# Fourier folds in two halves, bias rows of two gates in four buffers, and an earlier first gate chunk

**Profile.** The page is one execution under the profiler, slowest core; times in us unless marked ns, Lnnn a source line. Parts: engine busy times, 40 slices in busy tenths (PEclk is TensorE's granted clock), DMA queues, the critical chain, the costliest instruction groups (busy, mean ns, idle before and its releaser), DMA issues.

```text
span 963.2 us, 18217 instructions; the slowest of 8 cores (954.3 to 963.2 us)
## 1 busy us (share of the span) xinstructions
PE 880.2 (91%) x6487; PEld 444.6 (46%) x6487; DVE 334.2 (35%) x561; ACT 458.8 (48%) x697; POOL 185.9 (19%) x206
## 2 busy tenths in 40 slices
PE   1756988799899999999899999999999999999997
PEld 1323443465555555555544444444444444444443
DVE  0234675853233455555554312121111112111112
ACT  3036674798899999999644311111111111111111
POOL 3222321100000033323334111002332000000333
PEclk9967999789999999999999999999999999999999
DMA  8984820096580452222473998949332544430232
GB/s 172 162 211 142 169 79 12 19 153 157 85 142 2 115 106 71 87 89 89 105 159 68 195 133 122 140 57 162 108 110 88 75 58 68 66 42 1 88 131 88
DMA packets 55063, 99.37 MB, mean 103 GB/s; under 512 B 3376, under 2 KB 32560, under 8 KB 54848
## 3 DMA queue, kind: packets, MB, share of 16 engines
q0 software_dynamic: 37792, 46.47, 33.1%
q1 hardware_dynamic: 17184, 51.73, 16.6%
HBM read 125.58 MB, written 16.78 MB: 148 GB/s over the span
## 4 chain that ended last, share of the span: by engine, by line
PE 82%; DMA 7%; DVE 5%; issue 3%; ACT 2%; POOL 1%; DVEq 0%; SPq 0%; POOLq 0%; ACTq 0%
PE ps L847 16%; PE ps L834 16%; PE ps L829 16%; PE ps L642 11%; PE ps L666 7%; DMA wsh<-w_ada 5%; PE ps L537 5%; PE ps L728 4%; PE ps L799 1%; PE ps L697 1%; PE ps L814 1%; PE ps L600 1%; PE ps L721 1%; DMA ropet<-rope 1%; DMA G<-g 1%
## 5 line engine op out<-in xcount | busy, mean ns | idle before, releaser
L961 ACT ACTIVATE PT<-ps 128x1024 bf16<-128x1024 f32 x230 | 228.2, 1033 | 18.1 <-PE ps L642 14.9
L829 PE MATMUL ps<-h2T,wst 128*128 128x512 bf16 x704 | 166.3, 379 | 2.2 <-ACT sg L978 1.3
L642 PE MATMUL ps<-QT,KT 96*128 96x512 bf16 x512 | 167.1, 391 | 1.3 <-ACT PT L961 0.7
L834 PE MATMUL ps<-h2T,wst 128*128 128x512 bf16 x704 | 166.3, 379 | 0.2 <-DVE act L1296 0.2
L978 ACT ACTIVATE sg<-ps 128x512 f32<-128x512 f32 x88 | 52.6, 597 | 220.1 <-PE ps L829 220.1
L847 PE MATMUL ps<-wd,act 128*128 128x512 bf16 x704 | 152.3, 379 | 2.3 <-DVE act L1296 2.3
L1296 DVE TENSOR_TENSOR act<-sg,ps 128x512 bf16<-128x512 f32 x88 | 60.5, 687 | 216.4 <-PE ps L834 213.5
L666 PEld LDWEIGHTS ps<-Vt,PT 128*128 128x128 bf16 x1840 | 86.7, 99 | 63.6 <-issue 19.7
L847 PEld LDWEIGHTS ps<-wd,act 128*128 128x128 bf16 x704 | 68.7, 98 | 85.9 <-issue 3.3
L834 PEld LDWEIGHTS ps<-h2T,wst 128*128 128x128 bf16 x704 | 68.8, 98 | 83.6 <-issue 0.7
L829 PEld LDWEIGHTS ps<-h2T,wst 128*128 128x128 bf16 x704 | 68.4, 98 | 83.9 <-issue 3.2
(11 more groups left out here) (177 smaller groups left out, 817.5 us busy)
## 6 DMA issues: line engine op xcount, KB each, us to landing
wst<-w_gate POOLq DMA_DIRECT2D x10, 1024.0 KB, 11.9
wst<-w_up POOLq DMA_DIRECT2D x10, 1024.0 KB, 16.4
xst<-x SPq DMA_DIRECT2D x16, 512.0 KB, 7.2
wring<-w_ada POOLq DMA_DIRECT2D x4, 2048.0 KB, 18.9
p7x<-x SPq DMA_DIRECT2D x16, 512.0 KB, 5.3
x1s<-p7x SPq DMA_DIRECT2D x16, 512.0 KB, 3.1
p7x<-x1s SPq DMA_DIRECT2D x16, 512.0 KB, 4.2
out<-p7x SPq DMA_DIRECT2D x15, 512.0 KB, 2.8
```

The lines of the kernel that those rows point to most:

```text
L642: s = e.matmul(pb(n % 5), lhsT=k_of(h, n % 18), rhs=QTl[tq][0:96, h, :], start=True, stop=True)
L829: m = e.matmul(pb(6), lhsT=wst[k % 2][0][:, kc, fi * 128:(fi + 1) * 128], rhs=h2T[:, kc, tok:tok + 512], start=kc == 0, stop=kc == 7)
L834: m = e.matmul(pb(7), lhsT=wst[k % 2][1][:, kc, fi * 128:(fi + 1) * 128], rhs=h2T[:, kc, tok:tok + 512], start=kc == 0, stop=kc == 7)
L961: e.activation(out=pt_of(m)[:], in_=psum[:, n0 % 5:n0 % 5 + k, :].rearrange("p a b -> p (a b)"), func=AF.Exp).then_inc(a_exp, 1)
```

**Old kernel.**

| | before |
|---|---|
| median of 3 runs | 967.22 us (965.71 to 974.75) |
| the profiled execution | 964.82 us, span 963.2 us (slowest core, core 6) |
| spans of the 8 cores | 954.3 to 963.2 us |
| mean granted TensorE clock of the cores | 0.971 to 0.980 |
| TensorE matmul busy | 880.2 us, 91% |
| ScalarE, VectorE, GpSimd busy | 48%, 35%, 19% |

**Computes.**

```python
mod = silu(c) @ w_ada + b_ada                   # (1024 x 6144) weights
sh_m, sc_m, gt_m, sh_f, sc_f, gt_f = split(mod, 6)
h = modulate(rms_norm(x, g_pre_mix), sh_m, sc_m)
u_f, q_a, kv_a, kr_raw = split(h @ w_in, ...)   # u_f: 4 groups of 128 channels
...
attn = mla_attention(qn, qr, k_nope, k_rope, v)  # 2048 queries, 2304 keys, 8 heads
f = fft2(u_f by groups, axes=(positions, channels), norm="ortho").real
y = concat([einsum(f, w_fourier), attn]) @ w_out
x = x + gt_m * rms_norm(y, g_post_mix)          # gate 4 in the kernel
h2 = modulate(rms_norm(x, g_pre_ffn), sh_f, sc_f)
x = x + gt_f * rms_norm(swiglu(h2), g_post_ffn)  # gate 5 in the kernel
```

**Change tried.** The folds of groups 1 to 3 are made in two calls with a division or other work between them; the bias rows of gate 5 get two buffers of their own, so that their load no longer waits for gate 4; the weight chunk of gate 4 is loaded in the front as soon as the last input tile has been transposed, and no longer after the fourteenth attention group; and the side jobs stand in another order, with gate 4 ahead of the Fourier channel transforms and gate 5 behind them.

```diff
--- before.py
+++ after.py
@@ -81,8 +81,8 @@
 def side_jobs():
 
 
-    jobs = [(("ada", 2), 10)] + [(("ch", ci), 26 + ci) for ci in range(17)]
-    jobs += [(("gate", 4, nh), 40) for nh in range(2)] + [(("gate", 5, nh), 54) for nh in range(2)]
+    jobs = [(("ada", 2), 8)] + [(("gate", 4, nh), 16) for nh in range(2)]
+    jobs += [(("ch", ci), 31) for ci in range(17)] + [(("gate", 5, nh), 44) for nh in range(2)]
     pos = [(("pos", n, part), 0) for n in range(8) for part in range(2)]
     jobs += pos[:8] + [(("ada", 3), 85)] + pos[8:] + [(("mid",), 0)] + [(("wfo", i), 102) for i in range(8)]
     return jobs + [(("y", t, nh), 73 + 72 * (t // 4)) for t in range(NYA) for nh in range(2)]
@@ -298,7 +298,7 @@
     Rq4 = T("Rq4", [128, 2, 512], BF16, R6 + 25 * KB)
     kvn = T("kvn", [128, 512], BF16, R6 + 27 * KB)
     ropet = [T("ropet%d" % i, [128, 2, 512], F32, R8 + i * 4 * KB) for i in range(2)]
-    tmpb = [T("tmpb%d" % i, [128, 512], F32, R3 + (30 - 4 * i) * KB) for i in range(2)]
+    tmpb = [T("tmpb%d" % i, [128, 512], F32, R3 + (30, 28, 26, 22)[i] * KB) for i in range(4)]
     QTl = [T("QT%d" % g, [128, 8, 512], BF16, R2 + g * 8 * KB) for g in range(4)]
     PQ = T("PQ", [128, 16, 512], BF16, R5)
     catT = T("catT", [128, 8, S], BF16, R3)
@@ -1096,13 +1096,15 @@
             e.tensor_tensor(out=ends[:, :, 2], in0=UT[:, :, 512], in1=UT[:, :, 1536], op=ALU.subtract)
             e.tensor_tensor(out=u512[:], in0=UT[:, :, 512], in1=UT[:, :, 1536], op=ALU.add).then_inc(v_end, 1)
 
-        def fold(g):
+        def fold_in(g):
             if g == 0:
                 e.wait_ge(v_end, 1)
             else:
                 e.wait_ge(v_fold, g)
             e.tensor_tensor(out=efold[:, 1:1024], in0=UT[:, g, 1:1024], in1=UT[:, g, 2047:1024:-1], op=ALU.add)
             e.tensor_tensor(out=ofold[:, 1:1024], in0=UT[:, g, 1:1024], in1=UT[:, g, 2047:1024:-1], op=ALU.subtract).then_inc(v_eo, 1)
+
+        def fold_out(g):
             e.wait_ge(v_eo, g + 1)
             e.tensor_tensor(out=UT[:, g, 1:512], in0=efold[:, 1:512], in1=efold[:, 1023:512:-1], op=ALU.add)
             e.tensor_tensor(out=UT[:, g, 513:1024], in0=efold[:, 1:512], in1=efold[:, 1023:512:-1], op=ALU.subtract)
@@ -1168,9 +1170,10 @@
             G = G1 if n == 4 else G2
             sl = slice(nh * 512, (nh + 1) * 512)
             e.wait_ge(l_gate[n - 4], 48)
-            e.tensor_tensor(out=tmpb[nh][:], in0=pb(b), in1=tmpb[nh][:], op=ALU.add).then_inc(v_side, 1)
+            row = tmpb[nh + 2 * (n - 4)]
+            e.tensor_tensor(out=row[:], in0=pb(b), in1=row[:], op=ALU.add).then_inc(v_side, 1)
             e.wait_ge(v_side, JOB["gate", n, nh] + 1)
-            e.tensor_tensor(out=G[:, sl], in0=tmpb[nh][:], in1=G[:, sl], op=ALU.mult).then_inc(v_gate, 1)
+            e.tensor_tensor(out=G[:, sl], in0=row[:], in1=G[:, sl], op=ALU.mult).then_inc(v_gate, 1)
 
         def yscale(t):
             e.wait_ge(g_yrs, t + 1)
@@ -1251,19 +1254,26 @@
                     xscale(t)
 
         fold_ends()
-        fold(0)
+        fold_in(0)
+        fold_out(0)
         replicate()
-        fold(1)
+        fold_in(1)
         for m, (n0, k) in enumerate(GROUPS):
             if (n0 + k) // 18 > n0 // 18:
                 quotient(n0 // 18)
             for j in SIDE_END[m]:
                 evict(j)
             y_after(m)
+            if m == 10:
+                fold_out(1)
             if m == 13:
-                fold(2)
-            if m == 22:
-                fold(3)
+                fold_in(2)
+            if m == 16:
+                fold_out(2)
+            if m == 21:
+                fold_in(3)
+            if m == 24:
+                fold_out(3)
                 place_ends()
         e.wait_ge(p_at, 1)
         keep_heads(15, 5, v_cat)
@@ -1356,6 +1366,9 @@
                 e.wait_ge(v_wp, 8)
                 e.wait_ge(v_wpu, 8)
                 load_ada(2, wring[1], l_wa[1])
+            elif kind == "u" and ev[1:] == (4, 0):
+                e.wait_ge(p_t, 18)
+                load_ada(4, wring[0], l_wa[0])
             elif kind == "kr" and ev[1] != CTX:
                 g = LAT[ev[1]]
                 e.wait_ge(v_kr, ev[1] + 1)
@@ -1376,9 +1389,6 @@
                     e.wait_ge(l_rq, 64 * g)
                 e.tensor_tensor(out=Rq4[:, gr, :], in0=rq1[:], in1=rq2[:], op=ALU.add).then_inc(g_rq, 1)
         e.dma_start(out=csc[:], in_=csc_d).then_inc(l_csc, 16)
-        e.wait_ge(p_t, 18)
-        e.wait_ge(p_pv, 14)
-        load_ada(4, wring[0], l_wa[0])
         e.wait_ge(p_side, JOB["ada", 2] + 1)
         load_ada(5, wring[1], l_wa[1])
         e.wait_ge(p_side, JOB["gate", 5, 1] + 1)
@@ -1516,7 +1526,7 @@
                     load_rope(g + 2)
         def load_gate(i, G, row):
             for nh in range(2):
-                e.dma_start(out=tmpb[nh][:], in_=bada_d[i * 1024 + nh * 512:i * 1024 + (nh + 1) * 512].partition_broadcast(128)).then_inc(l_gate[0 if G is G1 else 1], 16)
+                e.dma_start(out=tmpb[nh + (0 if G is G1 else 2)][:], in_=bada_d[i * 1024 + nh * 512:i * 1024 + (nh + 1) * 512].partition_broadcast(128)).then_inc(l_gate[0 if G is G1 else 1], 16)
             e.dma_start(out=G[:], in_=g4_d[row, :].partition_broadcast(128)).then_inc(l_gate[0 if G is G1 else 1], 16)
 
         e.wait_ge(v_br, 16)
@@ -1524,14 +1534,13 @@
         e.wait_ge(p_bq, 16)
         e.wait_ge(a_xsq, 18)
         e.wait_ge(v_kvn, 5)
+        load_gate(ADA[4], G1, 1)
         e.wait_ge(v_fold, 4)
         e.wait_ge(v_end, 5)
-        load_gate(ADA[4], G1, 1)
+        load_gate(ADA[5], G2, 3)
         e.dma_start(out=altt[:], in_=alt_d).then_inc(l_alt, 16)
         e.wait_ge(p_side, JOB["ch", 16] + 1)
         e.dma_start(out=tabs[:], in_=dft_d).then_inc(l_tab, 16)
-        e.wait_ge(v_gate, 2)
-        load_gate(ADA[5], G2, 3)
         e.wait_ge(p_side, JOB["mid",] + 1)
 
         def load_p7(t):
```

**Outcome.** The edit saved 0.78% of the run time.

| | before | after |
|---|---|---|
| median | 967.0 us (10 runs) | 959.75 us (10 runs) |
| ratio of the runs of after to those of before | | 0.9922, 95% interval 0.9895 to 0.9949 |
| the profiled execution | 964.82 us | 958.38 us |
| spans of the 8 cores | 954.3 to 963.2 us, mean 960.2 | 951.2 to 956.8 us, mean 954.2 |
| mean granted TensorE clock of the cores | 0.971 to 0.980 | 0.977 to 0.985 |

The kernel became 7.5 us faster (0.0078 of 967.0).

A forecast was written before the change was run, and what follows sets the result against it. TensorE's stream was taken as the bound, ScalarE's exponentials close behind. Terms of 6.6 and 2.2 us gave 8.8 us on one core; with perhaps a microsecond back and less on other cores, 8 us was taken: 959.0 us, range 951.5 to 966.5.

The forecast's parts named there:

- The first wait: TensorE's 2.92 us wait for unit 0's division behind the second fold in VectorE's queue; with low clock, 6.6 us removed.
- Buffers of its own: At gate 5's first bank, whose bias rows wait for gate 4's buffers: separate buffers remove 2.2 us.
- Earlier side work: In slots where TensorE is not the only limit: filling them earlier is worth nothing by itself.
- The earlier weight load: Gate 4's load at the front's end, some 157 to 176 us: may hold rotary queries and give back a microsecond.
- The strongest way to the other side: Gate 4's load holds rotary queries until about 190 us, first division later, low clock stays: about 973 us; no separate chance.
- 8.8 us that were added up: Sum on the profiled core: 6.6 us at the first division plus 2.2 us at gate 5.

**Why the prediction came out right in size, and where a step missed.**

The kernel was forecast at 959.0 us and takes 959.75 us. The main cause of the measured gain is the first division of the attention, which no longer stands behind the second Fourier fold in VectorE's queue: with the folds split alone, the kernel was 6.1 us faster than before (ratio 0.9937, 0.9916 to 0.9958), and with the folds made whole again in the changed kernel it lost 4.7 us, a net in which smaller waits came and went too.

- *The first wait costs more than its own 2.92 us, 6.6 us in all, by the low clock behind it.* Right, and 6.1 us measured (interval 4.1 to 8.1). Before, TensorE waited 1.9 to 3.2 us there on all cores, and on 6 of 8 the second unit ran at a granted clock of 0.57 to 0.60 over 16 us and took 13.0 to 13.3 us. With the wait at 0.27 to 0.67 us the clock is 1.00 and the unit takes 8.6 us on all 8 cores. On the other two cores the second unit took 8.3 us at clock 1.00 behind a wait of 1.9 us, the shortest of the eight; so the long unit goes with the low clock, not with the wait by itself. Why these two kept the clock isn't shown. In the profiled executions they gained 2.3 us of span on the mean, the other six 7.2 us.
- *Buffers of its own take 2.2 us off gate 5.* The wait went, on all cores. With the four buffers alone the kernel was 4.3 us faster (interval 2.6 to 6.0 us), of which the attention's traces show 2.0 us. On top of the split folds they made it 1.4 us faster (0.9923 against 0.9937, with intervals that overlap). So the size of the term is open.
- *Earlier side work is worth nothing by itself.* This step failed. With the change's order replaced by the old one, the kernel took 0.9869 of the time before in place of 0.9922, some 5 us less; the two intervals just touch (0.9842 to 0.9897 and 0.9895 to 0.9949), but the traces show the loss on every core: a wait of 1.3 to 3.5 us in the middle of one channel transform, and a fourth unit of 11.5 us in place of 8.7 us.
- *The earlier weight load may hold the rotary queries and give back a microsecond.* This failed too, to the other side. VectorE went straight on to the work that needs those queries on 7 of 8 cores and waited 0.23 us on one. Issued at 159 to 163 us, the load runs where the DMA engines had been idle, and takes itself out of the stretch around 210 us where two loads of 2 MB ran one behind the other. With the old order of the side jobs the early load gave a ratio of 0.9869, the late one 0.9923: about 5 us.
- The strongest way to the other side, queries held until 190 us and a time of 973 us, didn't happen for the same reason.

So part of the agreement is luck. Split folds and four buffers by themselves, with the load and the order of before, gave 7.4 us of the 8.8 us that were added up for them. The load, put at up to a microsecond lost, gained about 5 us; the order, put at nothing, lost about 5 us; and the two cancelled.

Both have to do with one mechanism that the prediction passed over, although waits "for nothing that the profile shows" of 0.6 to 2.9 us were in the trace of before on 6 of 8 cores: TensorE waits for instructions while large loads keep the DMA engines busy. Two things show it. In the traces of all eight kernels, 50 waits for nothing shown of 0.58 to 4.42 us fall into the stretch from 185 to 300 us, and each ends 1.20 to 1.65 us behind the end of a packet of one instruction queue, q8. And with seven eighths of gate 5's weight load left out, the packet ahead of the wait at the channel transform comes earlier (21.3 to 22.4 us behind the first division, in place of 23.4 to 26.9 us), and the wait at the channel transform is gone on all 8 cores.

The kernel without most of that load was no faster (0.9927), as 4 of its cores had a like wait of 1.2 to 2.3 us some 55 us later, beside the load of the output projection's weights, and the slowest core sets the time. That wait too ends 1.4 to 1.65 us behind a q8 packet, on all 4, though the profile puts it to ScalarE on three of them. The 4 cores with neither wait had spans of 947.6 to 949.5 us and were as quick from first to last division as the cores with the old order. In the profiled execution of the changed kernel the two cores with the longest stretch between first and last division, 279.2 us each, have one the wait of 3.5 us at the channel transform and the other the later one; with the old order the longest is 274.0 us. So the traces show the order's loss as these two waits. That no other cost of the order is hidden under the smaller load isn't shown.

The Trainium skill's page "Runtime: NRT & Kernel Launch", section "Instruction fetch mechanics", says that an engine fetches its next block of instructions by a DMA queue of its own while it runs the present one, and that the cost of crossing from block to block is mostly hidden. The 50 waits that end behind packets of q8 agree with the first; with the old order and the early load, where no such wait was over 0.63 us, the trace agrees with the second, and in the changed kernel, with 1.3 to 3.5 us on 8 of 8 cores, it doesn't. The page "DMA: Bandwidth & Descriptors" of the Trainium skill, section "Queues, rings and completion order", says that a DMA engine takes turns between the queues that have work, a packet at a time; that would let data packets delay an instruction packet, but no run here shows the turns themselves.

**What to carry to other kernels.**

A long piece of work on an engine that isn't the bottleneck is worth cutting where a short step that the bottleneck waits for comes due in its middle; price the wait with the low clock behind it, not by its length alone. Read waits for nothing shown together with the DMA row and the packets of the instruction queues: if the waits stand at the same instruction on all cores and end behind such a packet, ask which load runs then, and move that load into an idle stretch. Time a bundle's parts one by one: here the best kernel was the change without its new order, at 0.9869 of the time before.

**What the runs showed of the hardware.**

- A wait of TensorE of 1.8 to 3.5 us in a stream that is otherwise dense was often followed by a stretch at the lower clock: 0.57 to 0.60 over 16 us behind the first division on 6 of 8 cores before (waits of 2.2 to 3.2 us), 0.79 or 0.80 over 8 us behind the wait at the channel transform on 3 of 8 cores (1.8, 3.5 and 3.5 us). It did not follow on 2 cores before (1.9 us) and on 5 after (1.3 to 2.1 us). Waits of 0.27 and 0.67 us at the first division left the clock at 1.00 on all cores.
- TensorE can stand still for up to 4.4 us with no engine named as the cause: each of the 50 such waits ended 1.20 to 1.65 us behind the end of a 16 KB packet of queue q8. The profile may name an engine all the same, as it named ScalarE for 3 of 4 waits at one instruction.
- The slowest core sets the time, and the cores of one execution differ by the waits that they meet: 954.3 to 963.2 us before, 947.6 to 956.4 us with an eighth of the load, where the 4 slow cores are those with the later wait, and 950.9 to 953.8 us with the old order. So one wait removed on all cores may not show while another strikes some of them.
